# Sums over partitions of squared rows: each TensorE product cut into two column halves

## The edit

Each of these products becomes two, with the first 64 columns of the stationary tile and with the rest (64 more, or 24 of an 88-column tile; a 32-column tile stays whole). Each half writes its own partitions of the same column of PSUM.

```diff
+def halves(rows):
+    return [slice(lo, min(lo + HD, rows)) for lo in range(0, rows, HD)]
...
         for j in range(T // self.W):
-            mm = pe.matmul(self.k.bank[7][0:self.W, j:j + 1], self.k.acc[:, j * self.W:(j + 1) * self.W], self.k.mask("ones", 1),
-                           start=True, stop=True)
+            for h in halves(self.W):
+                mm = pe.matmul(self.k.bank[7][h, j:j + 1], self.k.acc[:, j * self.W + h.start:j * self.W + h.stop],
+                               self.k.mask("ones", 1), start=True, stop=True)
...
                     for j in range(NT):
-                        mm = pe.matmul(B[6][0:rows(j), 8 * j + 2 * q:8 * j + 2 * q + 2], sq[:, q % 2, tok(j)], ends,
-                                       start=True, stop=True)
+                        for h in halves(rows(j)):
+                            mm = pe.matmul(B[6][h, 8 * j + 2 * q:8 * j + 2 * q + 2], sq[:, q % 2, j * P + h.start:j * P + h.stop], ends,
+                                           start=True, stop=True)
...
                     for j in range(NT):
-                        mm = pe.matmul(B[3][0:rows(j), 16 * i + j:16 * i + j + 1], sq[:, i % 2, tok(j)], ones, start=True, stop=True)
+                        for h in halves(rows(j)):
+                            mm = pe.matmul(B[3][h, 16 * i + j:16 * i + j + 1], sq[:, i % 2, j * P + h.start:j * P + h.stop], ones,
+                                           start=True, stop=True)
...
                         for kk in range(DK):
-                            mm = pe.matmul(B[6][:, mt:mt + 1], msq[:, kk, mt * P:(mt + 1) * P], ones, start=(kk == 0), stop=(kk == DK - 1))
+                            for h in halves(P):
+                                mm = pe.matmul(B[6][h, mt:mt + 1], msq[:, kk, mt * P + h.start:mt * P + h.stop], ones,
+                                               start=(kk == 0), stop=(kk == DK - 1))
...
                     for j in range(3 * 4):
-                        mm = pe.matmul(B[2][0:W, 8 * j + 2 * q:8 * j + 2 * q + 2], sq[:, q % 2, j * W:(j + 1) * W], ends,
-                                       start=True, stop=True)
+                        for h in halves(W):
+                            mm = pe.matmul(B[2][h, 8 * j + 2 * q:8 * j + 2 * q + 2], sq[:, q % 2, j * W + h.start:j * W + h.stop], ends,
+                                           start=True, stop=True)
```

## What the kernel has to compute

```python
def rmsnorm(x, g, eps=NORM_EPS):
    y = x * lax.rsqrt(jnp.mean(x * x, axis=-1, keepdims=True) + eps)
    return y * g
# rwkv7_group: the key is normalised per head of 64; the output has mean and variance per head
kk = kk / jnp.maximum(jnp.sqrt(jnp.sum(kk * kk, axis=-1, keepdims=True)), 1e-12)
var = jnp.mean(jnp.square(out - mean), axis=-1, keepdims=True)
# _layer: norms of the attention output, the memory (256 rows), the memory query and the result
o_mla = rmsnorm(o_mla, g_mla_out)
m = rmsnorm(mem, g_mem_kv)
x = x + memory_attn(rmsnorm(x, g_mem_q), mem_k, mem_v, w_q, w_out)
y = rmsnorm(x, g_final)
```

## The kernel as it stood

| | |
|---|---|
| median of three runs | 2344.28 us (2339.0 to 2347.64) |
| span of the profiled execution | 2347.7 us |
| PE (matmul) busy | 2198.9 us, 94% |
| PEld (weight load) busy | 2036.9 us, 87% |
| DVE (VectorE) busy | 1333.4 us, 57% |
| ACT (ScalarE) busy | 666.3 us, 28% |

### Profiler output for the unedited kernel

One profiled execution on the slowest core, in us unless ns is written; L12 is line 12 of the kernel. 1 busy time (PEld: TensorE's weight loads), 2 busy tenths in 40 slices (PEclk: granted clock), 3 DMA queues, 4 the chain that ended last, 5 costly groups with the idle time before them and its releaser, 6 DMA issues. The chain is left out here.

```text
span 2347.7 us, 51172 instructions
## 1 busy us (share of the span) xinstructions
PE 2198.9 (94%) x20986; PEld 2036.9 (87%) x20986; DVE 1333.4 (57%) x2616; ACT 666.3 (28%) x1349; POOL 118.5 (5%) x194
## 2 busy tenths in 40 slices
PE   7999999987879799997999998989999999999997
PEld 6999777766668799985899988989999999999997
DVE  6357555553355455553673164456666666666676
ACT  5120244433342344431131142222221112221121
POOL 0000100005300111110000000000000000000000
PEclk9999999998978999997999999999999999999998
DMA  4111100007523100004112153011111011111012
GB/s 156 45 46 46 39 12 12 7 1 195 145 84 97 34 4 4 4 11 128 32 41 81 37 198 106 28 61 46 55 55 46 28 46 46 55 54 46 28 52 75
DMA packets 81830, 134.03 MB, mean 57 GB/s; under 512 B 27186, under 2 KB 57779, under 8 KB 81491
## 3 DMA queue, kind: packets, MB, share of 16 engines
q1 hardware_dynamic: 70482, 119.22, 15.7%
q0 software_dynamic: 4224, 8.13, 1.4%
q10 hardware_dynamic: 6912, 3.54, 0.6%
HBM read 121.58 MB, written 9.29 MB: 56 GB/s over the span
## 5 line engine op out<-in xcount | busy, mean ns | idle before, releaser
L280 PE MATMUL psum<-high,ff_up 128*128 128x352 f32 x2112 | 516.9, 326 | 5.1 <-DVE ff_u L2907 2.9
L280 PEld LDWEIGHTS psum<-high,ff_up 128*128 128x128 f32 x2112 | 370.4, 189 | 6.9 <-DVE ff_u L2907 3.8
L280 PE MATMUL psum<-low,ff_up 128*128 128x352 f32 x1056 | 341.1, 323 | 0.0
L443 PE MATMUL psum<-h_high,pj_part 128*128 128x352 f32 x960 | 242.0, 330 | 14.8 <-DVE h_low L550 14.7
L280 PE MATMUL psum<-hid,ff_down 128*128 128x352 f32 x1440 | 234.4, 324 | 0.8 <-DVE x L2952 0.8
L280 PEld LDWEIGHTS psum<-hid,ff_down 128*128 128x128 f32 x1440 | 232.8, 188 | 1.1 <-DVE x L2952 1.1
L280 PEld LDWEIGHTS psum<-low,ff_up 128*128 128x128 f32 x1056 | 199.4, 189 | 0.0
L2952 DVE TENSOR_TENSOR x<-x,psum 128x352 f32<-128x352 f32 x264 | 136.3, 520 | 105.6 <-PE psum L280 105.4
L443 PEld LDWEIGHTS psum<-h_high,pj_part 128*128 128x128 f32 x960 | 171.6, 191 | 20.4 <-issue 10.5
L2797 ACT ACTIVATE ff_up<-ff_slot 128x1024 fp32r<-128x1024 f32 x46 | 48.3, 1051 | 391.0 <-PE psum L280 384.7
L443 PE MATMUL psum<-h_low,pj_part 128*128 128x352 f32 x480 | 157.2, 327 | 0.0
(11 more groups left out here) (434 smaller groups left out, 4341.3 us busy)
## 6 DMA issues: line engine op xcount, KB each, us to landing
ff_slot<-in_w_up SPq DMA_DIRECT2D x44, 512.0 KB, 3.6
ff_slot<-in_w_down SPq DMA_DIRECT2D x22, 512.0 KB, 3.6
pj_slot<-in_w_in SPq DMA_DIRECT2D x20, 512.0 KB, 3.6
mk_slot<-in_w_mkv SPq DMA_DIRECT2D x16, 512.0 KB, 3.9
mz_k<-in_memk SPq DMA_DIRECT2D x8, 1024.0 KB, 5.6
mz_v<-in_memv SPq DMA_DIRECT2D x8, 1024.0 KB, 7.7
ms_keys<-in_lat SPq DMA_DIRECT2D x56, 128.0 KB, 2.9
ms_keys<-in_lat POOLq DMA_DIRECT2D x48, 128.0 KB, 3.1
```

The source lines that it names most:

```text
L280: mm = pe.matmul(ps, w(a, kk), rhs(b, kk), start=(kk == 0 and n == 0), stop=(kk == nk - 1 and n == 2))
L443: mm = pe.matmul(ps, part[:, j, a, kk * P:(kk + 1) * P], third((H, L)[b][:, kk, :], n), start=(kk == 0 and i == 0), stop=(kk == DK - 1 and ...
```

## On the chip

Change in run time: +0.64%.

The changed kernel took 2360.15 us (median of 6 runs, 2356.99 to 2362.02) beside 2344.2 us for the kernel before: ratio 1.0064, 95% interval 1.0052 to 1.0075. It is slower, by 16 us; 5 us less was forecast.

A forecast was written before the change was run, and what follows sets the result against it. The prediction took TensorE, paced by loading weight columns, as the bound. Savings of 3 to 6.5 us, up to 2 us and perhaps 0.5 us, less some lost at waits, made 5 us less: 2339 us, range 2331 to 2347.

The forecast's parts named there:

- TensorE has almost no gaps in the two stages: Memory and key stage and output stage: about 4.8 us of named waits, so shorter products should mostly shorten the stage.
- The waits: Named TensorE waits in the memory and key and output stages: about 4.8 us, 3.3 at one wait for VectorE.
- 80 products of 128 columns, cut into 64 and 64: 160 passes at 119 to 122 ns become 320 at 39 to 51 ns: 3 to 6.5 us less.
- 72 products of 88 columns: Cut into 64 and 24: 144 passes at 76 ns become 288 at 30 to 39: up to 2 us less, or nothing.
- the final norm, put at 0.5 us less: Last norm, 3.65 us at about half clock, on the path ending the kernel: may give 0.5 us.
- The other side: Passes with one or two columns moving cost 75 ns or more at any width; 304 extra cost 5 us: 2350 us.

## Looking back

### Why the prediction was wrong

**The main cause.** 2339 us were forecast, and the changed kernel took 2360.15 beside 2344.2. The 88-column products were cut into 64 and 24 columns, and at every change between the two widths the next pass (each f32 product runs as two) starts late: 127 ns from the start of the last 64-column pass to that of the first 24-column one and 94 ns back, against 58 ns between passes of one 64-column half and 25 ns between 24-column ones. At the full clock twelve products take 4.21 us where whole ones took 1.97. With these products halved alone the kernel took 2372.7 us beside 2345.6 before; with the second half merely made 64 columns wide as well, the otherwise unchanged new kernel took 2331.2, and with the 64s of a batch put ahead of its 24s 2342.4. The section Key Properties of "TensorEngine Tiling (Array Packing)" in the Trainium skill says that changing the tiling mode, not just the tile, drains TensorE, and that different tiles can load and multiply in parallel. The trace agrees with the second, in equal halves whose loads start 7 ns apart; the 127 and 94 ns fit the first if 64 and 24 columns are two modes, which no run shows.

**That TensorE has almost no gaps in the two stages, so that the length of a product counts: right.** The output stage had 0.7 us of idle time to absorb a loss, and with the 128-column products alone halved most of the 15.0 us that the memory and key stage gained were still there at the end (11.4 us less in the medians, 14.8 in the profiled executions). The waits were put at about 4.8 us where the rows shown for them add up to 5.1; nothing hangs on it.

**That 80 products of 128 columns, cut into 64 and 64, save 3 to 6.5 us: right in kind, too small.** Halves were priced at 39 to 51 ns a pass from products with 88 and 128 columns moving. With one or two moving a pass takes 29 ns, a pair of them 58: the nine batches need 10.5 us from first to last start in place of 18.9, 8.4 us less. (Whole passes were priced at 122 ns, a mean over a stretch granted 0.91; at the full clock they start 112 ns apart.) The other 6.6 of the 15.0 us go with the clock, granted at 0.95 in this stage where it had been 0.84. The forecast had no term for that.

**That 72 products of 88 columns cost the same or up to 2 us less: the step that failed.** The 30 to 39 ns a pass came from rows in which both halves are 64 wide, and were carried over to 64 beside 24; a product of four passes so priced takes 120 to 156 ns, and it took 347. That the widths differ was written down and not asked about. The rows that the forecast used hold no change of width, but the trace of the kernel before does: in the key sums a 32-column tile follows eight of 128.

```profile
703.42 0.25 PE L1446 MATMUL psum<-masks,rp_sq 128*128 128x2 f32 x1
...
703.60 0.22 PE L1446 MATMUL psum<-masks,rp_sq 128*32 128x2 f32 x2
```

There 181 ns lie between the starts, against 112 between 128-column passes: 69 more, as many as from 64 to 24 columns (127 against 58). The output stage lost 19.1 us. At the full clock its four batches would lose 4 x (4.21 - 1.97) = 9.0 us; the other 10.1 go with the clock, granted at 0.50 in much of the stage: some 4 in the batches themselves, the rest in the projection units between them. The memory query norm lost another 3.9 us, and the final norm, put at 0.5 us less, 1.8. A fall of the clock was put at nothing.

**The other side, a fixed price of 75 ns a pass and 2350 us: right in sign, wrong in mechanism.** Its sum is too small: at 75 ns the 608 passes take 45.6 us in place of some 30, 15 more and not 5. That this comes near the measured 16 is luck: a pass of the unequal halves takes 87 ns in the mean (347 / 4), but not as a fixed price, for 64-column passes in alternating halves take 29 ns, and 24-column passes run every 25 ns when they stand together. The section Instruction Overhead of the same page of the Trainium skill gives each matmul some 60 cycles however few columns move; at 2.4 GHz, the full clock, that is an estimate of 25 ns, and the trace agrees.

**What stays open.** Why the clock fell. It fell in the output stage with the halves alternating (0.60) and with the 64s ahead of the 24s (0.63), and held at 1.00 with whole products and with two 64-column halves; TensorE had no idle time in either of the slow ones. Width changes alone do not explain it: the reordered batches have one each, and so have the batches with 64-column second halves, whose last product keeps 24 columns. What the two share, that only one half of TensorE's columns works at a time, was not tried by itself, and it cannot be the only cause: the clock also fell among the whole 128-column key sums of the kernel before, with TensorE busy throughout, and held among their equal halves (the first row is the kernel before, the second the kernel after):

```profile
705.00:710.00 5.00, 5.00 (x35) 4.98 (x34) 3.98 (x3) 0.95 (x2) 0.00 (x0) 0.72 0.75 235
...
705.00:710.00 5.00, 5.00 (x67) 4.83 (x65) 4.22 (x5) 2.49 (x3) 0.00 (x0) 1.00 0.50 156
```

Open, too, is whether any difference of width costs this, or only one like 64 to 24: halves of 64 and 40 columns were not run.

### What to carry to other kernels

Cutting a product with few moving columns into column halves pays when the halves have the same width and stand in alternation: 112 ns a pass became two of 29. Before cutting, look at the remainder: a tile that does not divide evenly is better padded to the width of its neighbour (2331 us here) or left whole (2334 us) than cut short (2360 us). Letting one width follow itself mends the batch, but not the stage: with the 64s ahead of the 24s the kernel still took 2342 us, so look at the granted clock of the whole stage afterwards, and not only at the batch.

### What the runs showed of the hardware

- A 64-column pass in each half of TensorE starts within 7 ns of its partner, and the pair takes 58 ns, where one 128-column pass took 112: a pass of half the columns takes half the time, and the two halves load side by side.
- From a 64-column pass to a 24-column one it takes 127 ns and back 94, where passes of one width follow each other every 58 and 25 ns, even though the two lie in different columns. From 128 columns to 32 it takes 181 ns, against 112.
- A stage whose TensorE is busy without a gap (35.33 of 35.33 us) can still be granted half the clock: 0.50 in the stretches between the unequal batches, for products of the projection that ran at 1.00 before.
